# SiLU by one Tanh, and inverse roots by Newton steps on GpSimd, in the later token groups of a gated DeltaNet layer

## The edit

For items 8 to 31 SiLU becomes (1 + tanh(x/2)) * x: one activation on ScalarE and one fused operation on VectorE. This is twice SiLU; the factors of two are taken up by constants (0.25, 4 and half the gain). The clip goes away. Most of these operations stand in an earlier slot than before. The inverse square roots of keys and outputs are started on VectorE from an integer estimate and refined by three Newton steps of four linked operations each on GpSimd; the plain inverse for the keys is a reciprocal on VectorE. ScalarE scales the output in a stage of its own, and the stages close and store go one slot later. Items 0 to 7 keep the old form. All waits are adapted.

```diff
+        TANH_TAPS = {7: (0, (0, 1)), 8: (0, (2, 3)), 13: (1, (0,)), 14: (1, (1,)), 16: (1, (2,)), 18: (1, (3,)),
+                     20: (2, (0, 1)), 21: (2, (2, 3))}
+        TANH = {9: (0, 0), 19: (0, 1), 22: (0, 2), 1: (1, 3)}
+        TANH_SILU = {10: (0, 0), 20: (0, 1), 23: (0, 2), 3: (1, 3)}
...
-                put(16, "close", main, 0)
-                put(18, "store", main, 0)
+                put(16 if main.item < H else 17, "close", main, 0)
+                put(18 if main.item < H else 19, "store", main, 0)
...
+                if p[0].item >= H:
+                    put(16, "root_k", p[0], 0)
...
                 put(12, "norm", b[-1], 0)
+                put(14, "scale", b[-1], 0)
...
+            def half_angle_tanh(it, f):
...
+                act.wait_ge(silu_done, NF * it + (f - 1))
+                src = acc[:, f % 2, META:GW] if f < 3 else proj[:, 1, 3 + META:3 + GW]
+                nc.scalar.activation(sig[:, f % 2, META:GW], src, ACT.Tanh, scale=0.5).then_inc(tanh_done, 1)
...
-                elif stage == "kk":
+                elif stage == "kk" and p.item < H:
...
+                elif stage == "scale" and p.item >= H:
+                    act.wait_ge(ms_rooted, p.item - H + 1)
+                    act.wait_ge(oT_ps, k)
+                    for c in range(n):
+                        nc.scalar.activation(o_n[:, c, :], o_of(p, c), ACT.Copy,
+                                             scale=root[:, 1, 1, c:c + 1]).then_inc(o_read, 1)
-                elif stage == "norm":
+                elif stage == "norm" and p.item < H:
...
@@ the silu of VectorE
+                if it >= H:
+                    nc.vector.scalar_tensor_tensor(dst[:, P:P + TC], sig[:, f % 2, META:GW], 1.0, src[:, META:GW],
+                                                   ALU.add, ALU.mult).then_inc(silu_done, 1)
+                    return
...
@@ VectorE, stage low
+                        nc.vector.tensor_scalar(n2[:], ssq[:, 1, 0, :], 0.25, L2_EPS, ALU.mult, ALU.add
+                                                ).then_inc(squares_read, 1)
+                        dve.wait_ge(squares_read, p.item - H + 1)
+                        link(nc.vector.reciprocal(rn2[:, 1, :], n2[:]))
...
+                    if p.item >= H:
+                        dve.wait_ge(vs_ready, p.first)
+                        link(nc.vector.tensor_scalar(root[:, 0, 0, :], n2[:], -0.5, None, ALU.mult))
+                        nc.vector.tensor_scalar(root[:, 0, 1, :].bitcast(i32), n2[:].bitcast(i32), -0.5, float(ROOT_SEED),
+                                                ALU.mult, ALU.add).then_inc(norm_seeded, 1)
...
@@ VectorE, stage norm
+                    if p.item >= H:
+                        dve.wait_ge(ms_ready, k + 1)
+                        link(nc.vector.tensor_scalar(root[:, 1, 0, :], o_ms[:], -0.5, None, ALU.mult))
+                        nc.vector.tensor_scalar(root[:, 1, 1, :].bitcast(i32), o_ms[:].bitcast(i32), -0.5, float(ROOT_SEED),
+                                                ALU.mult, ALU.add).then_inc(ms_seeded, 1)
...
@@ GpSimd
+            def inverse_root(kind, done):
+
+                minus_half, y, t = (root[:, kind, x, :] for x in range(3))
+                for turn in range(ROOT_STEPS):
+                    link(nc.gpsimd.tensor_tensor(t, y, y, ALU.mult))
+                    link(nc.gpsimd.tensor_tensor(t, t, minus_half, ALU.mult))
+                    link(nc.gpsimd.tensor_scalar(t, t, 1.5, None, ALU.add))
+                    step_done = nc.gpsimd.tensor_tensor(y, y, t, ALU.mult)
+                    if turn < ROOT_STEPS - 1 or done is None:
+                        link(step_done)
+                    else:
+                        step_done.then_inc(done, 1)
+                return y
...
+                elif stage == "root_k":
+                    pool.wait_ge(norm_seeded, p.item - H + 1)
+                    y = inverse_root(0, None)
+                    nc.gpsimd.tensor_tensor(norm[:, 1, :], n2[:], y, ALU.mult).then_inc(norm_rooted, 1)
+                elif stage == "norm" and p.item >= H:
+                    pool.wait_ge(ms_seeded, p.item - H + 1)
+                    inverse_root(1, ms_rooted)
```

More of the change, by code:

```diff
@@ L26 @@
 LN_EXP = "natural_log_exp_and_others"
+ROOT_SEED = 0x5F3759DF
+ROOT_STEPS = 3
 f32 = mybir.dt.float32
 f32r = mybir.dt.float32r
+i32 = mybir.dt.int32
 ALU = mybir.AluOpType
@@ L414, in gated_deltanet @@
         rn2 = sb("p2_rn2", [P, 2, TPG])
+        n2 = sb("p2_n2", [P, TPG])
+        root = sb("p2_root", [P, 2, 3, TPG])
+        half_gain = sb("p2_hgain", [P, 1])
         nD = pair("p2_nD", [P, 2, TPG])
@@ L444, in gated_deltanet, with conv_at, tap_at @@
         first_col = lambda it: META if it >= H else 0
+        def conv_at(it, f):
+            return NF * it + f + 1 if it < H else NF * H + (NF - 1) * (it - H) + f + 1
+        def tap_at(it, f):
+            return 4 * 3 * min(it, H) + 3 * 3 * max(it - H, 0) + (4 if it < H else 3) * f
         const_in = sem("p2_const_in")
@@ L473, in gated_deltanet @@
         norm_ready = sem("p2_norm_ready")
+        tanh_done = sem("p2_tanh_done")
+        squares_read = sem("p2_squares_read")
+        norm_seeded = sem("p2_norm_seeded")
+        norm_rooted = sem("p2_norm_rooted")
+        ms_seeded = sem("p2_ms_seeded")
+        ms_rooted = sem("p2_ms_rooted")
+        pool_chain = sem("p2_pool_chain")
         er_ready = sem("p2_er_ready")
@@ L546, in __init__ @@
                 self.evacuated, self.taps, self.sigmoid, self.silu, self.split = [], [], [], [], []
+                self.tanh = []
         FILL = (8, 9, 6, 8, 9, 8, 4, 10, 8, 8, 10, 8, 8, 4, 2, 5, 4, 4, 8, 13, 13, 13, 9, 13)
@@ L627, in schedule @@
                 put(12, "norm", b[-1], 0)
+                put(14, "scale", b[-1], 0)
             item = {0: p, 1: a}
+            by_tanh = {back: it - back >= H for back in item}
             for s, (back, f, parts) in TAPS.items():
-                base[s].taps += [(it - back, f, n) for n in parts if item[back]]
+                base[s].taps += [(it - back, f, n) for n in parts if item[back] and not by_tanh[back]]
+            for s, (f, parts) in TANH_TAPS.items():
+                base[s].taps += [(it, f, n) for n in parts if p and by_tanh[0]]
             for s, (back, f, parts) in SIGMOID.items():
-                base[s].sigmoid += [(it - back, f, n) for n in parts if item[back]]
+                base[s].sigmoid += [(it - back, f, n) for n in parts if item[back] and not by_tanh[back]]
+            for s, (back, f) in TANH.items():
+                base[s].tanh += [(it - back, f)] if item[back] and by_tanh[back] else []
             for s, (back, f) in SILU.items():
-                base[s].silu += [(item[back], it - back, f)] if item[back] else []
+                base[s].silu += [(item[back], it - back, f)] if item[back] and not by_tanh[back] else []
+            for s, (back, f) in TANH_SILU.items():
+                base[s].silu += [(item[back], it - back, f)] if item[back] and by_tanh[back] else []
             for s, (back, u) in (EVACUATE_META if opening else EVACUATE).items():
@@ L856, in evacuate @@
                 if (half_ == 0 or it >= H) and not (isinstance(it, int) and it == 0 and f < 2):
-                    if f % 2 == 0:
-                        act.wait_ge(conv_done, NF * it + (f - 1))
+                    if f == 1:
+                        act.wait_ge(silu_done, NF * it)
+                    elif f == 0:
+                        act.wait_ge(conv_done, conv_at(it - 1, 2))
                     else:
-                        act.wait_ge(silu_done if f == 1 else conv_done, NF * it + (f - 1))
+                        act.wait_ge(conv_done, conv_at(it, f - 2))
                 if it < H:
@@ L873, in evacuate @@
                 nc.scalar.activation(proj[:, f % 2, 3 + META:3 + GW], ps_p[f % 2][:], ACT.Copy).then_inc(proj_read, 2)
+            def half_angle_tanh(it, f):
+                if f < 3:
+                    act.wait_ge(conv_done, conv_at(it, f))
+                else:
+                    act.wait_ge(proj_read, 2 * NF * it + 2 * NF)
+                act.wait_ge(silu_done, NF * it + (f - 1))
+                src = acc[:, f % 2, META:GW] if f < 3 else proj[:, 1, 3 + META:3 + GW]
+                nc.scalar.activation(sig[:, f % 2, META:GW], src, ACT.Tanh, scale=0.5).then_inc(tanh_done, 1)
             def sigmoid(it, f, part):
@@ L899, in stage_of @@
                     act.wait_ge(k_ps, k + 1)
+                    if p.item > H:
+                        act.wait_ge(squares_read, p.item - H)
                     for c in range(n):
@@ L962, in step @@
                         sigmoid(item, f, part)
+                    for item, f in slot.tanh:
+                        half_angle_tanh(item, f)
                     for item, f, part in slot.split:
@@ L994, in convolve @@
                     if f < 3:
-                        dve.wait_ge(tap_done, 4 * (3 * it + f) + part)
```

(45 more changed lines are left out.)

## The program it belongs to

```python
def l2norm(x):
    return x * lax.rsqrt(jnp.sum(x * x, axis=-1, keepdims=True) + L2_EPS)

def gated_deltanet_mixer(h, norm_g, w_in, conv_w, a_log, dt_bias, o_norm, w_out):
    proj = rmsnorm(h, norm_g) @ w_in
    qkv = jax.nn.silu(causal_depthwise_conv(proj[..., :GDN_QKV_W], conv_w))
    z = proj[..., GDN_QKV_W:GDN_QKV_W + GDN_VAL_W]
    ...
    q = l2norm(q) * (GDN_DK ** -0.5)
    k = l2norm(k)
    # chunked gated delta rule over q, k, v, beta, g: output o
    ...
    o = rmsnorm(o, o_norm) * jax.nn.silu(z)
    return o @ w_out
```

## Where the time went without the edit

| what | value |
|---|---|
| median of 3 runs | 2722.41 us (2721.26 to 2723.49) |
| the profiled execution | 2721.43 us, its span 2719.6 us |
| TensorE (PE) busy over the span | 2464.4 us, 91% |
| VectorE (DVE) busy | 1665.6 us, 61% |
| ScalarE (ACT) busy | 1125.6 us, 41% |
| GpSimd (POOL) busy | 454.0 us, 17% |
| each 100 us between 900 and 1300 us | PE 95.4 to 96.1 us, DVE 75.8 to 76.1, ACT 43.5 to 49.6, POOL 5.4 to 7.4; granted clock 1.00 |
| 1500 to 1600 us, the mixer's end in it | PE 68.0 us, DVE 30.6, ACT 32.3; granted clock 0.64 |

### Profiler output for the unedited kernel

The page is one execution under the profiler, slowest core; times in us unless marked ns, Lnnn a source line. Parts: engine busy times, 40 slices in busy tenths (PEclk is TensorE's granted clock), DMA queues, the critical chain, the costliest instruction groups (busy, mean ns, idle before and its releaser), DMA issues. The chain is left out here.

```text
span 2719.6 us, 41905 instructions
## 1 busy us (share of the span) xinstructions
PE 2464.4 (91%) x14889; PEld 2032.4 (75%) x14889; DVE 1665.6 (61%) x3906; ACT 1125.6 (41%) x3374; POOL 454.0 (17%) x341
## 2 busy tenths in 40 slices
PE   5578888899999999999999689999998999999997
PEld 4477877777777777777777468878886777777775
DVE  4367777767777777777777333333333667666664
ACT  4244554544444444444444244423332233333332
POOL 0143333300000000000000012100000333323331
PEclk8689999999999999999999589999999999999998
DMA  7755454344544454344443167644456222222221
GB/s 192 210 199 176 151 195 152 114 148 157 173 150 135 146 190 156 125 155 137 136 157 100 46 197 259 245 156 144 174 203 238 100 76 82 88 72 78 70 72 49
DMA packets 274319, 394.67 MB, mean 145 GB/s; under 512 B 80066, under 2 KB 188178, under 8 KB 273714
## 3 DMA queue, kind: packets, MB, share of 16 engines
q1 hardware_dynamic: 241314, 370.85, 40.7%
q10 hardware_dynamic: 32800, 21.17, 2.7%
HBM read 268.56 MB, written 123.95 MB: 144 GB/s over the span
## 5 line engine op out<-in xcount | busy, mean ns | idle before, releaser
L1245 PE MATMUL p_psp<-xg,p_whi 128*128 128x512 f32 x1536 | 531.5, 412 | 0.0
L1245 PE MATMUL p_psp<-xg,p_wlo 128*128 128x512 f32 x768 | 317.7, 414 | 0.0
L1245 PEld LDWEIGHTS p_psp<-xg,p_whi 128*128 128x128 f32 x1536 | 280.6, 190 | 42.2
L1000 DVE SCALAR_TENSOR_TENSOR p_acc<-p_proj,p_taps,p_acc 128x512 f32<-128x512 f32 (+1 forms) x288 | 244.6, 849 | 4.6
L1267 PE MATMUL p_psp<-xg,p_whi 128*128 128x264 f32 x1024 | 220.4, 304 | 23.8 <-POOL p_wlo L1197 17.1
L1892 PE MATMUL first_q<-first_w,p_o 128*128 128x512 f32 (+1 forms) x864 | 207.0, 399 | 17.7 <-DVE first_w L1856 17.7
L880 ACT ACTIVATE p_sig<-p_sig 128x512 f32<-128x512 f32 (+1 forms) x128 | 81.3, 635 | 323.9 <-DVE p_sig L1002 323.9
L2438 PE MATMUL first_q<-first_w,p_hT 128*128 128x512 f32 x720 | 193.6, 408 | 11.8 <-DMA p_hT<-hT_dram 11.4
L1892 PEld LDWEIGHTS first_q<-first_w,p_o 128*128 128x128 f32 (+1 forms) x864 | 156.9, 184 | 61.0 <-issue 15.2
L2438 PE MATMUL p_pso<-p_wo,p_oT 128*128 128x512 f32 x768 | 194.0, 403 | 7.9 <-DVE p_oT L2349 4.2
L1267 PEld LDWEIGHTS p_psp<-xg,p_whi 128*128 128x128 f32 x1024 | 168.6, 197 | 26.4 <-issue 25.6
(11 more groups left out here) (272 smaller groups left out, 5016.7 us busy)
## 6 DMA issues: line engine op xcount, KB each, us to landing
p_whi<-w_dram SPq DMA_DIRECT2D x92, 512.0 KB, 4.2
p_wlo<-w_dram SPq DMA_DIRECT2D x92, 512.0 KB, 5.1
raw<-w_a_in SPq DMA_DIRECT2D x36, 512.0 KB, 6.5
w_dram<-p_whi SPq DMA_DIRECT2D x34, 512.0 KB, 3.6
w_dram<-p_wlo SPq DMA_DIRECT2D x34, 512.0 KB, 4.9
p_o<-hT_dram SPq DMA_DIRECT2D x34, 512.0 KB, 4.7
hT_dram<-p_hT SPq DMA_DIRECT2D x32, 512.0 KB, 3.4
p_hT<-hT_dram SPq DMA_DIRECT2D x30, 512.0 KB, 4.4
```

The lines of the kernel that those rows point to most:

```text
L1000: nc.vector.scalar_tensor_tensor(a, p[:, c + part:part + GW], w, a, ALU.mult, ALU.add).then_inc(tap_done, 1)
L1245: ins = nc.tensor.matmul(ps_p[f % 2][:], (w_hi, w_lo)[i][:, f, kc * P:(kc + 1) * P], xg[:, g % 2, j, kc, META:GW], start=r == 0, stop=r == ...
```

## Expected

TensorE was taken as the limit in the 24 later heads, 95 to 96% busy. Terms of 26 - 9 - 4 - 2 gave a gain of 11 us: 2711 us, range 2696 to 2726.

## Measured

New time over old: 0.9914, so faster.

The changed kernel takes 2698.87 us (median; 2697.54 to 2700.35) against 2722.52 us, a ratio of 0.9914 with a 95% interval of 0.9896 to 0.9931: 23.7 us less, about twice the 11 us that were forecast. The time lies inside the stated range.

What follows compares the result with a forecast made beforehand.

Steps and rivals of the forecast that it cites:

- Which waits end: 24 later heads: three TensorE waits can shorten, for keys, values (2.7 and 2.6 us in ten heads) and second chunk's state (5.7).
- What they are worth: Shorter TensorE waits for keys, values and state give 1.1 us a head, 26 us over the 24 later heads.
- The third that was taken back: 9 us off the 26: query silu now stands ahead of the first residual, and new GpSimd work slows VectorE.
- The GpSimd chain: Output norm's twelve dependent GpSimd operations: 0.3 us each, 3.6 us in all, fitting in about 5 us before Xt's copy.
- The last head: In the last head nothing hides the output norm's GpSimd chain: 3 to 4 us lost.
- The hand-over: Where the old and new forms overlap, some microseconds more are lost; 2 us in the sum.

## Looking back

### Why the direction was right and the size wrong

The main cause: with one Tanh in place of clip, Exp, Ln and Exp, four clips a head leave VectorE's queue and the SiLU products can stand one or two slots earlier in it, hardly making it wait (0.6 us a head, for the Tanh of the values). Keys, values, the chunk state and the weighted residual (the operand of the state's update) then no longer leave TensorE's matmuls idle. A head takes 38.65 us in place of 40.02.

Putting single pieces back into the changed kernel shows where these 1.37 us a head come from. With the four products back in their old slots a head took 39.36 us, so their place is worth 0.71 us. With four spare clips it took 39.09 us, 0.44 us more, and with eight spare passes on ScalarE 38.77 us, 0.12 us more; the pieces were put back one at a time and need not add up. The early slots need the short chain: with them and the old chain the kernel took 2824.7 us, 101 us more than before. The roots alone gain nothing: with them and the old SiLU it took 2735.3 us, and all the old waits were there.

- **Which waits end.** Predicted: those for keys, values and the state of the second chunk. Right: their idle time was 1.1 us a head on the matmuls and is 0.0 in the changed kernel.
- **What they are worth: the step that failed.** The gain was put at the matmuls' recorded idle time before keys, values and state, 1.1 us a head or 26 us in 24 heads, less a third: 0.7 us a head. Measured were 1.37 us a head net, 28.7 us in 21 heads. The stretch from 900 to 1300 us, before and after (busy us of TensorE, weight loads, VectorE, ScalarE and GpSimd, then the granted clock), shows what the sum left out:

```profile
900.00:1300.00 400.00, 382.73 (x2243) 311.82 (x2242) 303.97 (x841) 186.41 (x621) 25.56 (x20) 1.00 0.47 151
...
900.00:1300.00 400.00, 391.23 (x2325) 325.14 (x2324) 305.12 (x893) 143.36 (x515) 92.42 (x278) 1.00 0.47 153
```

  At 40.02 and 38.65 us a head, TensorE's idle time fell from 1.73 to 0.85 us a head, and its busy time fell too, from 38.29 to 37.80 us, for the same work at the same clock. These 0.49 us a head, a third of the gain, never showed as idle time of a matmul, and the sum had no term for them. The weight loads show where to look: before the change they stood still for 2.4 us a head for the same three results (10.0, 7.0 and 6.9 us in ten heads), and for 0.6 us more for a fourth, the weighted residual, which the sum did not name. In the kernel the wait stands ahead of the weight load and the matmul alike, so a late result stops the load too, whichever operand of the pair it is, and the matmul's idle time is what is left when the matmuls issued before have run out. That the stopped loads lengthen the busy time fits these rows; no run changed the loads by themselves, and the ends of matmuls are modelled in the profile.
- **The third that was taken back.** 9 us, 0.4 us a head, were set aside for the first residual and for a VectorE slowed by GpSimd. New waits of about that size came, mostly for another reason. TensorE waits 0.3 us a head for the copy of Xt (the transposed block that the triangular solve needs next), since the transposes of the scaled output, one slot later now, no longer stand in between. It waits 0.1 us for an inverse from memory (0.4 us on the weight load) and 0.1 us for the first residual. VectorE was not slowed on the whole: its convolution steps took 748 ns on average against 781 before.
- **The GpSimd chain.** Predicted: 0.3 us a step, 3.6 us in all, and it fits. Right: 3.6 us, and the next copy of Xt waited for TensorE and not for the chain. But the roots' half is not free: with the roots, the later closing stage and the old SiLU the kernel is 12.6 us slower (2735.3 against 2722.8 us), 0.3 us a head of it the new wait for Xt.
- **The last head.** Predicted: 3 to 4 us lost. Right where it happens: TensorE's wait for the scaled output there grew from 2.38 to 5.77 us. The span after the last copy of the state is the same all the same (1172.0 and 1171.9 us); the 3 us came back somewhere in the later stages, which the change does not touch, and this is not explained. In the four other kernels with the same chain in the last head that part took 1174.0 to 1174.6 us, so a loss of some 2 us there is not excluded.
- **The hand-over.** Put at 2 us, measured 4.4 us over three heads. With the roots but the old SiLU, where no table is loaded, it already cost 2.4 us. In the changed kernel ScalarE loads a function table seven times there, 1.28 us each, six of them in pairs before and behind a Ln:

```profile
L993 ACT ACT_TABLE_LOAD x3 | 3.8, 1283 | 0.1
L994 ACT ACT_TABLE_LOAD x3 | 3.8, 1283 | 0.1
L919 ACT ACT_TABLE_LOAD x1 | 1.3, 1283 | 0.0
```

These are groups of the changed kernel between 540 and 610 us; the kernel before has none there. They show what the roots are for. With the Tanh, but Ln and Exp kept for the norms, four such loads stand in every head, and the kernel took 2846.4 us. So the roots' half costs 12.6 us by itself and is what makes the other half possible.

The Trainium skill (ScalarE: Activation LUTs, section "What ACT_TABLE_LOAD costs") gives about 1283 ns for a load, as measured here, and a drain of some 1.4 us with it. The traces show no such drain: in the kernel with Tanh, Ln and Exp the next activation starts within 0.03 us of the load's end (954.83 + 1.28 = 956.11, next start 956.13), and in the changed kernel a load starts 0.02 us behind the activation before it (552.91 + 0.22 = 553.13, load at 553.15). Its section "Table sets: the hidden batching unit" puts tanh with exp in one set, and the trace agrees: the decays' Exp between two Tanh needs no load. It also has ln and exp in a common set; here a load stood before the Ln and another before the Exp behind it, every time, so by the measurement a Ln and an Exp behind a Tanh cost two loads and not one.

ScalarE's freed time had little part in it: with eight spare passes of 0.63 us a head put back, the median head took the same 38.55 us, the mean 0.12 us more, and the kernel 2704.7 us. On VectorE it counts what stands ahead of what. With the products in their old slots its work was the same as in the changed kernel, and half of what the heads had gained was lost (the whole kernel took 2719.3 us). Four spare clips of 0.42 us, which nothing reads, put back in the old places made TensorE wait 0.45 us a head for the first residual, and the time went to 2713.2 us, though VectorE has idle time in every head.

### What to carry to other kernels

On an engine that works in order, the place of an operation in the queue can be worth more than its length: here 0.71 us a head for the place of four products, 0.44 us for the length of four clips. A shorter chain pays in full only when the operation is also moved to where it can now run (about half of it came without the move), and the move without the shorter chain cost 101 us. Price a wait of TensorE from the idle time of its weight loads as well as of its matmuls: what is won when the wait goes can lie between the two. Before changing a function on ScalarE, look at which functions stand between its calls: a table load of 1.28 us on each change can cost more than all that was saved, and moving the odd function to an idle engine can be worth its own price.

### What the runs showed of the hardware that was not expected

**GpSimd beside VectorE.** The last product of the keys' root is of the same form as the Newton steps, 128x4, yet takes 1.0 us and not 0.2. Timeline of the changed kernel:

```profile
962.88 0.99 POOL L1319 TENSOR_TENSOR p_norm<-p_n,p_root 128x4 f32<-128x4 f32 x1
...
963.07 0.73 DVE L1056 SCALAR_TENSOR_TENSOR p_acc<-p_proj,p_taps,p_acc 128x512 f32<-128x512 f32 x1
```

It ends at 963.87, just behind a VectorE operation with two large inputs from on-chip memory, which ends at 963.80. Its median over the 24 heads is 997 ns, its shortest 201 ns. The Trainium skill (GPSIMD Engine Reference, section "1. Specifications") says that GpSimd contends with VectorE instructions that have two such inputs, and this row fits that. No run here tried it by itself.

**The clock.** In the kernel with four table loads a head TensorE is still 90 to 94% busy in each 100 us between 600 and 1600 us, yet its mean granted clock there is 0.85 to 0.95, between its two levels of 1.2 and 2.4 GHz, after waits of up to 2.2 us in each head. The kernel before, 95 to 96% busy between 900 and 1300 us, had 1.00. In the kernel with the loads a head took 5.3 us more than before: TensorE's idle time rose from 1.73 to 3.06 us a head, and its busy time from 38.29 to 42.27.
